# A ninth slot of keys and values, and a new order of the third phase, in a one-layer decoder kernel

## The edit

1. kT, kiT and v1 get a ninth slot. Pair p writes slot (p % 8 + 8 (p // 8)) mod 9: pairs 0 to 7 slots 0 to 7, pair 8 slot 8, pairs 9 to 15 slots 0 to 6. The waits before a write follow this. An index matmul of 512 columns that would run over the end of the ring is cut in two of 256.
2. `first(p)` is true at p = 0 alone. Step 7 then holds A(8) and step 8 has the three phases of any other. The scan's state is cleared by POOL at X(8) k = 0 instead of at A(8) k = 0.
3. The third phase is written anew (`s_third`): S k = 0 to 3, X k = 19, A k = 0 and 1, S k = 4 and 5, then O k = 0 to 3, then A k = 2 to 8, O k = 4, A k = 9 to 11, the first O2, A k = 12, the second O2. ACT makes the silus of xs, B, z and the first half of B and C right behind F, and the scan state's copy Hbf moves behind the copy of X k = 19.
4. The norms of O k = 3 and k = 4 are worked tile by tile: four more small operations on ACT for each pair and norm pair.
5. The scratch for the index keys' layer norm (kiraw, kicen, kirs) shares the memory of yoff_sb and t2_sb, with waits for it.

```diff
-    kT = take(BF16, [128, L])
-    kiT = take(BF16, [128, L])
-    v1 = take(BF16, [128, nt, 192])
+    kT = take(BF16, [128, L + 256])
+    kiT = take(BF16, [128, L + 256])
+    v1 = take(BF16, [128, nt + 2, 192])
...
-    kiraw, kicen, kirs = [take(F32, [128, 256]) for _ in range(3)]
...
+    kiraw, kicen, kirs = flat(yoff_sb)[:, 0:256], flat(yoff_sb)[:, 256:512], flat(t2_sb)[:, 0:256]
...
+    def slot(p):
+        return (p % NPS + NPS * (p // NPS)) % (NPS + 1)
+    def attended_before(p):
+        s = p // NPS
+        return max(s * NPS if p % NPS else (s - 1) * NPS, 0)
+    def keyed_before(p):
+        return min(p + 2, NP)
...
     def first(p):
-        return p < NP and p % NPS == 0
+        return p == 0
...
     def s_mix(po, pa):
         o, a, t = cut("O", po, 5), cut("A", pa, 13), cut("O2", po, 2)
-        return a[0:2] + o[0:4] + a[2:8] + o[4:5] + a[8:11] + t + a[11:13]
+        return o[0:4] + a[2:9] + o[4:5] + a[9:12] + t[0:1] + a[12:13] + t[1:2]
+
+    def s_third(ps, po, pa):
+        return (cut("S", ps, 4) + s_X(po, 19, 20) + cut("A", pa, 2) + cut("S", ps, 6)[4:5]
+                + weave(cut("S", ps, 6)[5:6], s_mix(po, pa)))
...
-            order += cut("F", p - 2, 1) + s_X(p - 1, 19, 20)
-            order += weave(cut("S", p, 6), s_mix(p - 1, pa)[0:9]) + s_mix(p - 1, pa)[9:]
+            order += cut("F", p - 2, 1) + s_third(p, p - 1, pa)
...
+            s0 = slot(p - p % NPS + c // 256) * 256
+            whole = wd <= 256 or s0 < NPS * 256
...
-                act.wait_ge(p_qk, AU[2 * (p - q)])
+                act.wait_ge(p_qk, AU[2 * attended_before(p)])
...
+                act.wait_ge(o_yoff, 3 * 2 * (p - 1))
+                act.wait_ge(o_H, 2 * (p - 1))
                 e.activation(out=kiraw, in_=bb(0)[:, 256:512], func=AF.Copy).then_inc(a_kiraw, 1)
...
         def stage_S(p, k):
-            if k == 4:
+            if k == 3:
...
             elif k == 2:
+                act.wait_ge(a_kiT, keyed_before(p))
                 act.wait_ge(p_yoff, u + 1)
...
-                e.activation(out=sd1, in_=ss1, func=AF.Ln, scale=1.0 / 1024, bias=eps).then_inc(a_r1, 1)
...
+                    e.activation(out=sd1[:, a:a + 1], in_=ss1[:, a:a + 1], func=AF.Ln, scale=1.0 / 1024,
+                                 bias=eps).then_inc(a_r1, 1)
...
+            if k == 0 and u % nt == 0:
+                pool.wait_ge(a_Hbf, u)
+                e.memset(flat(H_sb), 0.0).then_inc(o_init, 1)
```

More of the change, by code:

```diff
@@ L456, in build @@
                            + cut("AN", p, 2) + dn[8:16])
-            order += cut("F", p - 2, 1) + s_X(p - 1, 19, 20)
-            order += s_mix(p - 1, p if p < NP else -1)
-            order += s_I(p) + cut("T", p, 1) + cut("AN", pa, 2) + cut("SN", p, 1)
-            order += weave(cut("S", p, 6), s_mix(-1, pa)[0:9]) + s_mix(-1, pa)[9:]
+            order += cut("F", p - 2, 1) + s_third(-1, p - 1, p if p < NP else -1)
+            order += s_I(p) + cut("T", p, 1) + cut("AN", pa, 2) + cut("SN", p, 1) + s_third(p, -1, pa)
         else:
@@ L629, in stage_I @@
             pe.wait_ge(*a_free[bk + 1])
+            s0 = slot(p - p % NPS + c // 256) * 256
+            whole = wd <= 256 or s0 < NPS * 256
             for half in range(2):
-                mm = e.matmul(out=ab(bk + half)[:, 0:wd], lhsT=qiT[half * 64:(half + 1) * 64, hp, a * 128:(a + 1) * 128],
-                              rhs=kiT[half * 64:(half + 1) * 64, c:c + wd], start=True, stop=True)
+                lhsT = qiT[half * 64:(half + 1) * 64, hp, a * 128:(a + 1) * 128]
+                ki = kiT[half * 64:(half + 1) * 64, :]
+                w0 = wd if whole else 256
+                mm = e.matmul(out=ab(bk + half)[:, 0:w0], lhsT=lhsT, rhs=ki[:, s0:s0 + w0], start=True, stop=True)
+                if not whole:
+                    mm = e.matmul(out=ab(bk + half)[:, 256:wd], lhsT=lhsT, rhs=ki[:, 0:wd - 256], start=True, stop=True)
             mm.then_inc(p_idx, 1)
@@ L647, in stage_AT @@
                 for g in range(2):
-                    e.matmul(out=ab(g), lhsT=kT[g * 64:(g + 1) * 64, j * 128:(j + 1) * 128],
+                    e.matmul(out=ab(g), lhsT=kT[g * 64:(g + 1) * 64, js * 128:(js + 1) * 128],
                              rhs=qT[p % 2][g * 64:(g + 1) * 64, :, a * 128:(a + 1) * 128], start=True, stop=False)
@@ L666, in stage_AT @@
                 for g in range(2):
-                    mm = e.matmul(out=ab(2 + g), lhsT=v1[:, j - 1, 64 * g:64 * g + 128], rhs=E_sb[n % 2][:, g, :],
+                    mm = e.matmul(out=ab(2 + g), lhsT=v1[:, tile_at(j - 1), 64 * g:64 * g + 128], rhs=E_sb[n % 2][:, g, :],
                                   start=(j == 1), stop=(j == i + 1))
@@ L1013, in stage_S @@
                 e.activation(out=flat(sz[p % 2]), in_=flat(sz[p % 2]), func=AF.Silu).then_inc(a_sz, 1)
+            if k in (3, 4):
+                bk = 3 if k == 3 else 0
                 act.wait_ge(p_yoff, 2 * p)
-                for c4 in range(4):
-                    act.wait_ge(p_BC, 2 * p + c4 // 2 + 1)
-                    bk = 3 if c4 < 2 else 0
+                act.wait_ge(p_BC, 2 * p + k - 2)
+                for c4 in (2 * k - 6, 2 * k - 5):
                     e.activation(out=BCT[:, c4, :], in_=ab(bk)[:, (c4 % 2) * 256:(c4 % 2) * 256 + 256], func=AF.Silu,
@@ L1073, in stage_X @@
                                  func=AF.Copy, scale=rsg[:, g:g + 1]).then_inc(a_gn, 1)
-                act.wait_ge(o_H, u + 1)
-                act.wait_ge(p_yoff, u + 1)
-                e.activation(out=flat(Hbf), in_=flat(H_sb), func=AF.Copy).then_inc(a_Hbf, 1)
             elif k == 9:
@@ L1082, in stage_X @@
                              in_=pT[:, 0:512].rearrange("p (a b) -> p a b", a=4), func=AF.Copy).then_inc(a_mixS, 1)
+                act.wait_ge(o_H, u + 1)
+                act.wait_ge(p_yoff, u + 1)
+                e.activation(out=flat(Hbf), in_=flat(H_sb), func=AF.Copy).then_inc(a_Hbf, 1)
         def stage_O(p, k):
```

55 lines of the change are left out of this document (28 added, 27 removed).

## What the kernel has to compute

```python
u = rms_norm(h, norm_pre_mix)
q, k, v, qi, ki, wi, z, xbc, dt = split(u @ w_in)          # 8 query heads, 2 key heads, 4 index heads
ki = layer_norm(ki)
# attention of a query on the 256 keys with the best index score at or before it
score = sum_h wi[t,h] * relu(qi[t,h] . ki[s])              # causal; top 256 of s
attn  = softmax(q.k/8 + bias(t-s) over the chosen s) @ v
# state space mixer, chunks of 128 tokens
xs, B, C = silu(causal_conv4(xbc) + conv_b)
y   = chunked_scan(xs, B, C, softplus(dt + dt_bias)) + xs * d_skip
ssd = rms_norm_grouped(y * silu(z))
h = h + rms_norm(concat(attn, ssd) @ w_out, norm_post_mix)
h = h + rms_norm(square(relu(rms_norm(h) @ w_up)) @ w_down, norm_post_mlp)
```

## Where the time went without the edit

| what | us |
|---|---|
| median of 3 runs (2973.12 to 3102.39) | 2974.5 |
| the profiled execution's own time | 2973.28 |
| its span, slowest core (core 6) | 2971.7 |
| spans of the eight cores | 2952.1 to 2971.7 |

### Profiler output for the unedited kernel

The page is one execution under the profiler, slowest core; times in us unless marked ns, Lnnn a source line. Parts: engine busy times, 40 slices in busy tenths (PEclk is TensorE's granted clock), DMA queues, the critical chain, the costliest instruction groups (busy, mean ns, idle before and its releaser), DMA issues.

```text
span 2971.7 us, 46224 instructions; the slowest of 8 cores (2952.1 to 2971.7 us)
## 1 busy us (share of the span) xinstructions
PE 2243.5 (75%) x14451; PEld 1377.7 (46%) x14573; DVE 1880.9 (63%) x3147; ACT 1524.7 (51%) x2707; POOL 1144.0 (38%) x916
## 2 busy tenths in 40 slices
PE   1454788888787888766869797988788887883967
PEld 0342546464544535324447464646363644531525
DVE  1138175878789899894003648497979899899000
ACT  3233555555555555534555555555565555543541
POOL 1024344444363514422325353535252442512533
PEclk9875898989898988987979898989989898896988
DMA  9899956555445535332456565545453544431346
GB/s 290 271 275 176 214 178 202 175 195 174 163 151 177 167 110 187 126 107 79 144 168 203 188 206 178 198 172 192 169 185 128 188 138 140 160 107 64 135 149 206
DMA packets 159632, 507.58 MB, mean 171 GB/s; under 512 B 15521, under 2 KB 45217, under 8 KB 156322
## 3 DMA queue, kind: packets, MB, share of 16 engines
q1 hardware_dynamic: 148354, 489.42, 49.5%
q0 software_dynamic: 11040, 15.21, 3.3%
HBM read 480.45 MB, written 42.99 MB: 176 GB/s over the span
## 4 chain that ended last, share of the span: by engine, by line
PE 43%; DVE 23%; ACT 11%; issue 8%; DMA 6%; POOL 5%; SPq 2%; DVEq 0%; ACTq 0%; POOLq 0%
DVE arena L1271 15%; PE be L828 9%; PE be L815 7%; PE be L550 6%; DVE arena L1238 4%; DMA arena<-x 3%; PE be L793 3%; PE al L651 3%; PE be L613 2%; DMA arena<-wblk 2%; PE al L667 2%; PE al L648 2%; PE be L734 2%; DVE arena L1278 1%; POOL arena L1447 1%
## 5 line engine op out<-in xcount | busy, mean ns | idle before, releaser
L1271 DVE TENSOR_SCALAR_CACHE_REDUCE arena<-arena 128x384 int8<-128x384 f32 (+6 forms) x728 | 1045.5, 1473 | 0.8 <-issue 0.8
L1238 DVE SCALAR_TENSOR_TENSOR arena<-arena 128x512 f32<-128x512 f32 (+3 forms) x320 | 348.4, 1097 | 565.1 <-ACT arena L972 542.2
L815 PE MATMUL be<-arena 128*128 128x256 bf16 x4096 | 509.4, 283 | 26.1 <-ACT arena L1128 19.4
L828 PE MATMUL be<-arena 128*128 128x512 bf16 x1993 | 476.9, 384 | 8.5 <-DMA arena<-wblk 4.7
L985 ACT ACTIVATE arena<-al 128x1024 bf16<-128x1024 f32 x272 | 277.8, 1021 | 376.1 <-PE al L651 248.5
L1447 POOL TENSOR_TENSOR arena<-arena 128x512 bf16<-128x512 f32 x256 | 304.4, 1194 | 428.6 <-ACT arena L1128 428.3
L815 PEld LDWEIGHTS be<-arena 128*128 128x128 bf16 x4096 | 405.7, 101 | 114.6 <-issue 50.1
L828 PEld LDWEIGHTS be<-arena 128*128 128x128 bf16 x2048 | 203.0, 99 | 250.3 <-issue 23.8
L550 PE MATMUL be<-arena 128*128 128x256 bf16 x2048 | 267.6, 295 | 16.9 <-DMA arena<-wblk 15.5
L1128 ACT ACTIVATE arena<-be 128x512 f32<-128x512 f32 x256 | 153.0, 598 | 179.1 <-PE be L815 166.4
L550 PEld LDWEIGHTS be<-arena 128*128 128x128 bf16 x2048 | 215.6, 106 | 62.9 <-issue 18.6
(11 more groups left out here) (182 smaller groups left out, 3250.4 us busy)
## 6 DMA issues: line engine op xcount, KB each, us to landing
arena<-wblk SPq DMA_DIRECT2D x752, 512.0 KB, 4.6
arena<-x SPq DMA_DIRECT2D x64, 512.0 KB, 4.7
arena<-w_up SPq DMA_DIRECT2D x16, 1024.0 KB, 11.8
out<-arena SPq DMA_DIRECT2D x32, 512.0 KB, 3.0
arena<-w_in SPq DMA_DIRECT2D x8, 1408.0 KB, 14.7
...
```

What stands on the lines that cost most here:

```text
L815: mm = e.matmul(out=bb(k % 2)[:, f * 256:(f + 1) * 256], lhsT=wv[:, kc, f * 128:(f + 1) * 128], rhs=hnT[:, kc, :], start=(kc == 0), stop=( ...
L828: mm = e.matmul(out=bb(2 * a + nh), lhsT=aT[:, 4 * fg + f4, a * 128:(a + 1) * 128], rhs=w[:, f4, :], start=(fg == 0 and f4 == 0), stop=(fg ...
L1238: e.scalar_tensor_tensor(out=Sc, in0=rr[n % 2][:, half, 0:wd], scalar=wI[p % 2][:, a, h:h + 1], in1=pert[:, c:c + wd] if h == 0 else Sc, o ...
L1271: e.tensor_scalar(out=junk8[:, a, 0:n], in0=S2[:, a, 0:n], scalar1=thr[:, a:a + 1], scalar2=None, op0=ALU.is_ge, op1=ALU.add, accum_out=cn ...
```

## Timing with the edit

The kernel now needs 2.8% less time.

| | before | changed |
|---|---|---|
| median of the runs, us | 2973.8 | 2887.35 (4 runs, 2885.23 to 2889.63) |
| ratio to before | | 0.9717, 95% interval 0.9698 to 0.9736 |
| span of the slowest core, us | 2971.7 (core 6) | 2885.3 (core 1) |
| mean granted clock of the two dies | 0.879, 0.878 | 0.905, 0.905 |

The changed kernel is faster by 86 us where 63 were forecast. The page's line of engines, of the slowest core, answers to the earlier trace rows: PE and DVE have the same work in a shorter span.

What follows compares the result with a forecast made beforehand. No engine was full: PE, busy 75%, waited on ACT's silu and DVE's masks, and ran slowly after waits. Terms 34.8 + 20 + 5 + 3 = 63 us off 2973.3 gave 2910 us, range 2870 to 2943.

Steps and rivals of the forecast that it cites:

- The likeliest case: Whole kernel: 63 us off the profiled 2973.3, giving 2910; 2890 to 2930 held 60%.
- The turn: Between the sequences, steps 7 and 8: regular phases of 251.8 us replace 286.6, so I(9) starts 34.8 us earlier.
- The check on record: Sign in the changed profile: I(9) starts some 175 us behind the mask of pair 7, where it was 213.
- the replay: Step 12's third phase reordered with old durations: 61.4 becomes 59.6 us, with PE waits of 4.3, 1.3, 5.9 and 3.4.
- the term of 20 us: Third phases of steps 2 to 5, 7, 8 and 9 to 13: 1.8 us gained in each of eleven.
- 0.7 a chain: Norms in two halves: each ACT norm chain in the third phase takes 0.7 us longer, the first 5.8 for 5.1.
- I take 8.5: O's 32 matmuls in the third phase: 8.5 us, between 7.3 at full clock and twice that at half.
- The same blocks run at the same pace: Third phase from A k = 2 on: blocks keep their old pace, 0.6 us less without S k = 5.
- The rival that the phase stays cold: Third phase: PE stays below 2.4 GHz through A's ten blocks, 18 us lost a phase, 3128 us in all; 4%.
- The table load: ACT in the third phase: load 1.28 us, B's silu ending 2.86 after its start, PE waiting 4.3 at X k = 19.
- The rival "the replay is too hard on the new order": Third phase: ACT's copies and PE's waits overlap better, 7 us a phase gained, 2853 us in all; 15%.
- Start and tail: Start: convolutions ahead of the wait for x's norm, 5 us; step 16: norms tile by tile, 3 us.

Runs made afterwards that it cites:

- e6: The changed kernel with the old order of the third phase and the old place of the silus: ratio to before 0.9751, 13 us slower than changed.
- e5: The changed kernel with the norms of O k = 3 and 4 over both tiles at once again: ratio to before 0.9653, 16 us faster than changed.
- b1: The changed kernel with A k = 4 placed ahead of A k = 2: ratio to before 0.961, 29 us faster than changed.
- e4: The changed kernel with the exception for pair 8 put back, so steps 7 and 8 as before: ratio to before 0.9878.

## Review

### Why the prediction was right, and where it was not

The direction and the range held: 2887.35 us against 2910, inside 2870 to 2943. The likeliest case gave 63 us and 86 were measured, so the sum was short by 23.

- **What was missed: the move of Hbf's copy.** It is told in point 3 of the change, and no term of the sum has it. The working counts the copy only as one of "two copies (0.6 each)" in the third phase. It never asks what stood behind the copy at its old place in the first phase. Two runs give its worth: 26 to 29 us when taken out of the changed kernel, 29 when put into the one before. That covers the shortfall of 23, and a little more: other terms were too large by the rest. I had even used the victims as evidence: "the first phase of step 13 takes 42.8 us, of which DVE is busy 30.1, so PE paces DVE there". The phase of step 9, 38.4 us in the earlier trace rows, has the same matmuls but for the length of the index row, and the difference should have been asked after.
- **The turn** was sized 34.8 from whole phases. Alone it measured 29.4, since the second phase with AT(7) took 95.6 us and not 91. In the changed kernel it is 36.9 with the shorter third phases, against 38.4. The check on record, I(9) some 175 us behind the mask of pair 7, came to 171.5: the mask's end was at 1350.4, I(9) starts at 1521.9. PE does not stand at the start of step 8, and pair 15's wait is 32.7, not the same 26, because PE arrives earlier at a mask that DVE sets.
- **The third phase**: the replay's waits hold within 0.5 us, but the phase that it replayed came to 61.6 us on the core shown, not 59.6, and its gain of 1.8 was measured as 2.8 in the mean of the cores for step 12 and as 2.2 for the nine regular steps. That the term of 20 us came out near is in part luck, since two errors in it are large and opposed. The order shortens a third phase by 3 us (e6). The norms tile by tile lengthen it by 2.4 (e5), where I had 0.7 a chain, 1.4 for both: each wait is 0.9 longer, and the clock behind them adds 0.7. The sum left out steps 6 and 14, where DVE would take the gain back, and kept it in full in the eleven others. Over all thirteen the runs show that the first phases take back a third to a half: 19 of 38 us in e6, 14 of 32 in e5, 17 of 48 in b1. End to end the order is worth 13 us and tile by tile costs 16.
- **The clock.** "I take 8.5" for O (8.75 measured) held. "The same blocks run at the same pace" from A k = 2 on did not: 64 matmuls took 9.97 us, where full pace is 7.3 and the first 32 had lost only 1.6 before. That is 1.1 of the 2.0 us by which the phase came out longer than replayed; the start of A k = 2, the wait at O2 and what follows it make 0.3 each. The rival that the phase stays cold is out, by the same row: PE is back at full clock with the blocks behind these 64. In the rule of the Trainium skill, "TensorE: Matmul & The Clock Gate", section "Part 1: The HAM clock gate", the clock falls after idle time; this trace agrees so far, with 3.62 us for 16 matmuls after a wait of 3.68 in step 12. It does not fall each time: in 46 of the 104 such places the 16 took less than 2 us. The slow stretches made the new order worth less, not a loss.
- **The table load** took 1.28 us again, and the silu of B ended 2.87 us after its start, so the wait at X k = 19 is 4.60 as the row said. By the 2.66 us of the Trainium skill, "ScalarE: Activation LUTs", section "What ACT_TABLE_LOAD costs", it would have been an estimated 6.0.
- **The rival "the replay is too hard on the new order"** was to come out at 2853 and had its reasons in the third phase. The 23 us that were found lay mainly in the first.
- **Start and tail** gave 3.8 and 2.2 for 5 and 3.

What stays open: how the turn and the rest add up (30 alone, 36 to 46 for the rest, 86 together). The traces place part of the gap. From I(6) to I(9), in the mean of the cores (of 0 to 3 in e4), the turn alone gives 28 us, the rest alone 6, and both together 39: what the rest gains there is partly lost at the wait for pair 7's mask, which is 32.2 us in e4 (core 5) for 25.8 before, unless the turn removes it. Another 6 us lie in the start, whose length differs between executions of the same kernel (337 and 334 us to I(2) in two of the changed one). How the gain of whole norms is shared between the two stays open as well.
